# Loads of 4 MB instead of 2 MB in parts of a weight stream, another cut of its last 6 MB, and two stores issued by ScalarE

**Profile.** The page is one execution under the profiler, slowest core; times in us unless marked ns, Lnnn a source line. Parts: engine busy times, 40 slices in busy tenths (PEclk is TensorE's granted clock), DMA queues, the critical chain, the costliest instruction groups (busy, mean ns, idle before and its releaser), DMA issues.

```text
span 466.7 us, 5899 instructions; the slowest of 8 cores (464.6 to 466.7 us)
## 1 busy us (share of the span) xinstructions
PE 366.1 (78%) x2346; PEld 185.0 (40%) x2346; DVE 62.1 (13%) x199; ACT 68.4 (15%) x187; POOL 15.0 (3%) x26
## 2 busy tenths in 40 slices
PE   2988989899996799997787676676876686946695
PEld 2732326899992343332222221222322421322344
DVE  1300101110158921000000100000001300000001
ACT  2100001200175342111110010000200110000201
POOL 1000000000024400000000000000000000000000
PEclk9999999999997889999988899989889998999999
DMA  7999999999999999999999999999999999999995
GB/s 212 328 337 351 342 340 341 336 350 345 340 338 345 352 334 340 339 345 340 354 340 343 343 347 344 340 343 355 341 344 344 345 345 347 345 315 345 324 342 179
DMA packets 13538, 156.13 MB, mean 335 GB/s; under 512 B 1548, under 2 KB 2444, under 8 KB 4552
## 3 DMA queue, kind: packets, MB, share of 16 engines
q1 hardware_dynamic: 13004, 154.95, 97.1%
q10 hardware_dynamic: 508, 0.80, 0.6%
HBM read 154.85 MB, written 0.91 MB: 334 GB/s over the span
## 4 chain that ended last, share of the span: by engine, by line
DMA 52%; PE 28%; SPq 9%; issue 3%; DVE 3%; ACT 2%; another core or an unknown queue 1%; DVEq 0%; ACTq 0%
DMA w_sb<-stream 52%; PE psum L740 15%; SPq L389 9%; PE psum L712 8%; ACT hidden_room_sb L550 2%; PE psum L685 1%; DVE taps_sum_sb L1073 1%; PE psum L660 1%; DVE taps_sum_sb L1068 0%; PE psum L826 0%; PE psum L734 0%; PE psum L900 0%; PE psum L642 0%; DVE norm_room_sb L975 0%
## 5 line engine op out<-in xcount | busy, mean ns | idle before, releaser
L740 PE MATMUL psum<-w_sb,norm_room_sb 128*64 128x512 f32 (+2 forms) x640 | 141.3, 586 | 45.1 <-DMA w_sb<-stream 39.5
L740 PEld LDWEIGHTS psum<-w_sb,norm_room_sb 128*64 128x64 f32 x640 | 49.2, 144 | 127.3 <-issue 121.7
L740 PE MATMUL psum<-w_sb,hidden_room_sb 128*64 128x512 f32 x176 | 47.4, 683 | 15.6 <-DMA w_sb<-stream 15.3
L685 PE MATMUL psum<-w_sb,norm_room_sb 128*32 128x512 f32 (+1 forms) x576 | 53.8, 522 | 6.5 <-DMA w_sb<-stream 6.4
L712 PE MATMUL psum<-hidden_room_sb,w_sb 128*128 128x96 f32 x352 | 39.7, 275 | 0.0
L712 PEld LDWEIGHTS psum<-hidden_room_sb,w_sb 128*128 128x128 f32 x352 | 39.5, 192 | 0.4 <-issue 0.4
L685 PEld LDWEIGHTS psum<-w_sb,norm_room_sb 128*32 128x32 f32 x576 | 20.8, 109 | 38.1 <-issue 35.5
L740 PEld LDWEIGHTS psum<-w_sb,hidden_room_sb 128*64 128x64 f32 x176 | 15.3, 156 | 45.7 <-issue 45.7
L1135 DVE SCALAR_TENSOR_TENSOR w_sb<-psum,r_sb,norm_room_sb 128x512 f32<-128x512 f32 (+1 forms) x9 | 6.4, 706 | 159.9 <-PE psum L740 123.6
L900 PE MATMUL psum<-w_sb,hidden_room_sb 128*64 128x128 f32 (+2 forms) x182 | 21.9, 377 | 5.9 <-DMA w_sb<-stream 5.9
L660 PE MATMUL psum<-x_room_sb,w_sb 128*128 128x96 f32 x96 | 13.3, 301 | 8.9 <-DVE x_room_sb L960 8.7
(11 more groups left out here) (111 smaller groups left out, 135.9 us busy)
## 6 DMA issues: line engine op xcount, KB each, us to landing
w_sb<-stream SPq DMA_DIRECT2D x70, 2048.0 KB, 48.5
w_sb<-stream SPq DMA_DIRECT2D x13, 512.0 KB, 31.0
x_gains_sb<-x_gains ACTq DMA_DIRECT2D x1, 404.0 KB, 7.1
w_sb<-stream SPq DMA_DIRECT2D x1, 256.0 KB, 16.9
w_sb<-stream SPq DMA_DIRECT2D x2, 128.0 KB, 15.3
new_c<-h_c_sb SPq DMA_DIRECT2D x1, 256.0 KB
new_a<-ext_a_sb SPq DMA_DIRECT2D x1, 220.0 KB
par_sb<-par ACTq DMA_DIRECT2D x1, 192.0 KB, 12.8
```

The source lines that it names most:

```text
L685: mm = pe.matmul(psum[s * GROUP:(s + 1) * GROUP, EARLY_BANK[t] + g, 0:2 * width], xn[:, k, g * GROUP:(g + 1) * GROUP], weights(c, at + 2 * ...
L740: mm = pe.matmul(psum[half_rows(h), b, 0:rhs[h].shape[-1]], lhs[h], rhs[h], start=start, stop=stop)
```

**Starting point.**

| what | value |
|---|---|
| time, median of 3 | 469.52 us (469.39 to 470.01) |
| profiled execution: its own time | 468.7 us |
| its span, slowest core (core 0) | 466.7 us |
| spans of the 8 cores | 464.6 to 466.7 us |
| TensorE busy (core 0) | 366.1 us, 78% of the span |
| ScalarE, VectorE busy | 68.4 us, 62.1 us |
| HBM read, written (core 0) | 154.85 MB, 0.91 MB |
| mean rate over the span | 334 GB/s |
| granted TensorE clock, cores | 0.878 to 0.956 |

**Reference program.**

```python
for l in range(2):
    x = x + 0.5 * swiglu(rmsnorm(x, norm_g[l, 0]), ffn_w_in[l, 0], ffn_w_out[l, 0])
    h = rmsnorm(x, norm_g[l, 1])
    # l = 0: m = [gated 31-tap causal convolution + layer norm | gated 3-tap convolution], in and out projections
    # l = 1: m = causal means over windows 2/4/8/16, less h, times pool_w by channel group
    x = x + m
    x = x + 0.5 * swiglu(rmsnorm(x, norm_g[l, 2]), ffn_w_in[l, 1], ffn_w_out[l, 1])
y = rmsnorm(x, final_norm_g)
# returned beside y: the last rows of each mixer's input (new_a, new_b; new_c and old_c of the pooling mixer)
```

**Change tried.** Where TensorE is not far behind the stream, two neighbouring units of the ring are filled by one load of 4 MB (32 KB of each partition), issued when both units are free, and TensorE waits for all of it. The ring has nine units and a load doesn't wrap, so one unit in nine stays a load of its own. The stretch from column 51,200 to column 147,456 keeps 2 MB loads, as do the first loads and the spare one. Landings are counted by 12 semaphores in turn instead of one for each slot. The tail of 6 MB is cut in 13 pieces (1 MB at first, 128 KB for each of the last four) instead of 11 of 512 KB, one of 256 KB and two of 128 KB. The stores of new_c and old_c are issued by ScalarE between its two sums of squares, and the stores wait for the eighth of the 13 pieces instead of the eleventh of 14. VectorE waits for its last scaled columns ahead of the final reciprocal instead of behind it.

```diff
-RING, SLOT = 9, 2 * PAIR
+UNIT, RING = 2 * PAIR, 9
+LANDINGS = 12
...
-LOAD_AT = [0, *range(PAIR, CHUNK_AT[-1] + 1, SLOT)]
-LOADS = len(LOAD_AT) - 1
-SPARE_LOAD = LOAD_AT.index(CHUNK_AT[SPARE_CHUNK])
-TAIL_LOADS, TAIL_PIECES = 3, 11
-TAIL = LOADS - TAIL_LOADS
-TAIL_AT = [LOAD_AT[TAIL] + n * 2 * HALF for n in range(TAIL_PIECES)]
-TAIL_AT += [CHUNK_AT[-1] - n * RIGHT for n in (8, 4, 2, 0)]
-STORES_AFTER = TAIL_PIECES - 1
+SPARE_AT, END = CHUNK_AT[SPARE_CHUNK], CHUNK_AT[-1]
+TAIL_UNITS = 3
+TAIL_BEGIN = END - TAIL_UNITS * UNIT
+NARROW = CHUNK_AT[A_BASE] - 4 * UNIT, CHUNK_AT[LATE_FFN_BASE[1]] - 4 * UNIT
+EARLY_UNITS, LATE_UNITS = 2, 2
+
+def units_at(column, unit):
+
+    if column < PAIR + 2 * UNIT or NARROW[0] <= column < NARROW[1] or column >= TAIL_BEGIN:
+        return 1
+    room = NARROW[0] - column if column < NARROW[0] else TAIL_BEGIN - column
+    return min(EARLY_UNITS if column < NARROW[0] else LATE_UNITS, RING - unit % RING, room // UNIT)
+
+def plan():
+
+    loads, column, unit = [(0, 0, 1)], PAIR, 1
+    while column < END:
+        if column == SPARE_AT:
+            loads.append((column, None, 1))
+        else:
+            loads.append((column, unit, units_at(column, unit)))
+            unit += loads[-1][2]
+        column += loads[-1][2] * UNIT
+    return loads
+
+PLAN = plan()
+LOADS = len(PLAN)
+LOAD_AT = [column for column, _, _ in PLAN] + [END]
...
+TAIL_PIECES = (2048, 2048, 1536, 1024, 1536, 1024, 768, 768, 512, 256, 256, 256, 256)
+TAIL_AT = [TAIL_BEGIN + sum(TAIL_PIECES[:n]) for n in range(len(TAIL_PIECES) + 1)]
+STORES_AFTER = len(TAIL_PIECES) - 6
...
             def room(i):
 
-                if i != SPARE_LOAD and ring_order(i) >= RING:
-                    sp.wait_ge(w_used, used_with(ring_load(ring_order(i) - RING)))
+                column, unit, n = PLAN[i]
+                if i != SPARE_LOAD and unit + n > RING:
+                    sp.wait_ge(w_used, used_for(unit + n - 1 - RING))
...
-                fetch(LOAD_AT[i], LOAD_AT[i + 1]).then_inc(w_landed[load_slot(i)], 16)
+                fetch(LOAD_AT[i], LOAD_AT[i + 1]).then_inc(w_landed[i % LANDINGS], 16)
...
             sp.dma_start(a["new_b"], ext_b[:, :, :]).then_inc(stored, 16)
-            sp.wait_ge(hist_c_landed, 32)
-            for h in range(2):
-                sp.dma_start(a["old_c"][h], hist_c[h * ROWS + STEP:h * ROWS + HC, :]).then_inc(stored, 16)
-            sp.wait_ge(h_ready, 1)
-            sp.dma_start(a["new_c"], h_c[:, :]).then_inc(stored, 16)
             sp.wait_ge(y_second, 1)
...
                            accum_out=square_sum[:, 0:1]).then_inc(squared2, 1)
+            act.wait_ge(tail_landed[STORES_AFTER], 16)
+            act.wait_ge(h_ready, 1)
+            act.dma_start(a["new_c"], h_c[:, :]).then_inc(stored, 16)
+            act.wait_ge(hist_c_landed, 32)
+            for h in range(2):
+                act.dma_start(a["old_c"][h], hist_c[h * ROWS + STEP:h * ROWS + HC, :]).then_inc(stored, 16)
             act.wait_ge(w_used, CHUNKS)
...
+            dve.wait_ge(x2g_ready, 4)
             inverse(FINAL_NORM)
-            dve.wait_ge(x2g_ready, 4)
```

More of the change, by code:

```diff
@@ L150 @@
 CHUNK_AT = [sum(chunk_cols(c) for c in range(n)) for n in range(CHUNKS + 1)]
-LOAD_AT = [0, *range(PAIR, CHUNK_AT[-1] + 1, SLOT)]
-LOADS = len(LOAD_AT) - 1
-SPARE_LOAD = LOAD_AT.index(CHUNK_AT[SPARE_CHUNK])
-TAIL_LOADS, TAIL_PIECES = 3, 11
-TAIL = LOADS - TAIL_LOADS
-TAIL_AT = [LOAD_AT[TAIL] + n * 2 * HALF for n in range(TAIL_PIECES)]
-TAIL_AT += [CHUNK_AT[-1] - n * RIGHT for n in (8, 4, 2, 0)]
-STORES_AFTER = TAIL_PIECES - 1
-assert LOAD_AT[-1] == CHUNK_AT[-1] and LOAD_AT[TAIL] == TAIL_AT[0]
+SPARE_AT, END = CHUNK_AT[SPARE_CHUNK], CHUNK_AT[-1]
[21 more added lines that the diff above has]
+LOAD_AT = [column for column, _, _ in PLAN] + [END]
+SPARE_LOAD = LOAD_AT.index(SPARE_AT)
+TAIL = LOAD_AT.index(TAIL_BEGIN)
+TAIL_PIECES = (2048, 2048, 1536, 1024, 1536, 1024, 768, 768, 512, 256, 256, 256, 256)
+TAIL_AT = [TAIL_BEGIN + sum(TAIL_PIECES[:n]) for n in range(len(TAIL_PIECES) + 1)]
+STORES_AFTER = len(TAIL_PIECES) - 6
+assert TAIL_AT[-1] == END and {*LOAD_AT[TAIL:]} <= {*TAIL_AT}
 GAP = P
@@ L166, in load_of, with used_for @@
     return sum(at <= column for at in LOAD_AT) - 1
[L169 to L180, removed]
 def loads_begun_by(c):
     return [i for i in range(LOADS) if load_of(CHUNK_AT[c] - 1) < i <= load_of(CHUNK_AT[c + 1] - 1)]
-def used_with(i):
-    return next(c for c in range(CHUNKS) if CHUNK_AT[c + 1] >= LOAD_AT[i + 1]) + 1
+def used_for(unit):
+    i = next(i for i in range(LOADS) if i != SPARE_LOAD and PLAN[i][1] <= unit < PLAN[i][1] + PLAN[i][2])
+    end = PAIR if i == 0 else LOAD_AT[i] + (unit + 1 - PLAN[i][1]) * UNIT
+    return next(c for c in range(CHUNKS) if CHUNK_AT[c + 1] >= end) + 1
 def parts(lo, hi):
@@ L201, in place @@
     i = load_of(column)
-    return load_slot(i) * SLOT + column - LOAD_AT[i]
+    unit = RING if i == SPARE_LOAD else PLAN[i][1] % RING
+    return unit * UNIT + column - LOAD_AT[i]
 def build(nc, a):
@@ L212, in sem @@
             return ctx.enter_context(nc.semaphore(name))
-        w = sb("w", [P, (RING + 1) * SLOT])
+        w = sb("w", [P, (RING + 1) * UNIT])
         par = sb("par", [P, PARAMS])
@@ L252, in build @@
         rows = sb("rows", [2 * LATE_ROWS, HALF + LATE_ROWS * P])
-        spare_room = w[:, RING * SLOT:(RING + 1) * SLOT]
+        spare_room = w[:, RING * UNIT:(RING + 1) * UNIT]
         spread = [spare_room[:, i * HALF:(i + 1) * HALF] for i in range(LATE_ROWS)]
@@ L314, in half_cols @@
             return slice(h * HALF // 2, (h + 1) * HALF // 2)
-        w_landed = [sem(f"w_landed{i}") for i in range(RING + 1)]
+        w_landed = [sem(f"w_landed{i}") for i in range(LANDINGS)]
         x_landed, par_landed, rows_landed = sem("x_landed"), sem("par_landed"), sem("rows_landed")
@@ L633, in landed @@
                     if i < TAIL:
-                        pe.wait_ge(w_landed[load_slot(i)], 16 if i == SPARE_LOAD else 16 * (ring_order(i) // RING + 1))
+                        pe.wait_ge(w_landed[i % LANDINGS], 16 * (i // LANDINGS + 1))
             def tile(c, t):
```

**After the run.** The kernel needs nearly the same time, 0.17% less.

The changed kernel took 468.76 us (median of 22 runs, 467.61 to 470.73) beside 469.56 us for the kernel before (22 runs, 468.83 to 470.58): a ratio of 0.9983, with a 95% interval of 0.9975 to 0.9991, or 0.4 to 1.2 us less. The profiled execution of the changed kernel took 469.68 us, more than its median, so the two profiles can't be subtracted from each other to find these 0.8 us. They are good for what is the same in every core.

The account below looks back on a forecast made before the run. The prediction took the weight stream to bound the kernel, with TensorE following it. From 469.5 us it took 0.8 for the stream, 0.2 net at the end and 0.1 for the reciprocal: 468.4 us, range 466.6 to 470.4.

Parts of the forecast that it names:

- the stream: Weight stream: twenty pairs of 2 MB loads become 4 MB loads, 160 fewer packets per engine, 0.8 us less.
- the end: After the stream: 0.2 us net from last pieces against ScalarE's stores, and 0.1 us for the reciprocal.
- a gain of over 0.2%: Whole kernel: faster by over 0.2%, chance 0.5, beside 0.34 for within 0.2%.
- a start time of 5 ns for each packet: DMA stream: starting a packet costs 5 ns, estimated from 194 ns for 4 KB against four in 760 ns.
- TensorE at the tail: Before the tail: 4 MB at once, TensorE doesn't catch up, stores delay last pieces: 471 us; slower by over 0.2%, 0.16.
- The queue doesn't run dry: Load queue: loads take 39.7 us to land, so ring units coming free some 6 us late don't empty it.
- The last pieces of 128 KB: Tail: four last pieces bring back perhaps 0.5 us of TensorE's 1.97 us behind the last landing.
- The stores at ScalarE: Last microseconds: stores share the stream, issues (1.65 us for old_c) precede ScalarE's square; 0.2 us net gain with last pieces.
- The moved wait on VectorE: Final reciprocal: it no longer waits after it, 0.1 us less.

**Why the prediction was near in time, and which step was wrong.**

The prediction said 468.4 us, 1.1 us less than before; 468.76 us was measured, 0.8 us less. The time was near by luck: 0.8 of the 1.1 us were to come from the stream and 0.3 from the end, and in the runs the stream brought none and the new end 0.66 us. The forecast had held a gain of over 0.2% the likelier; 0.17% was measured.

**The main cause of the measured outcome.** The gain comes from the new end of the kernel and not from the larger loads. With the new end alone and all loads at 2 MB the kernel took 468.96 us beside 469.45 (ratio 0.9986, 0.9977 to 0.9995); with the 4 MB loads alone it took 469.69 us (1.0000, 0.9990 to 1.0009). Of the 0.66 us (0.0014 x 469.45) of the new end the traces show 0.30 to 0.35 us outright: the path from the last statistics matmul to the store of y is 1.89 us in all cores before and 1.54 to 1.59 us in all cores after. Ahead of it, TensorE ended 0.75 to 0.83 us after the last landing before and 0.57 or 0.58 with the cut of the tail alone, so up to 0.2 us more may come from the finer last pieces. That part isn't shown in the time: the cut alone had a ratio of 0.9999 (0.9989 to 1.0010) and the stores alone 0.9997 (0.9986 to 1.0008), intervals that leave room for 0.4 us or more either way.

**The stream: 0.8 us were forecast, none came.** The step took a start time of 5 ns for each packet, from loads with 4 KB rows beside loads with 16 KB rows (338 and 345 GB/s), and carried it on to rows of 32 KB. That a 32 KB row becomes one packet was right (13,538 packets before, 10,514 after). But a packet of 16 KB takes 762 ns and one of 32 KB 1524, which is 2 x 762: nothing is left to save there. The rate from 220 to 430 us was 343 to 345 GB/s by core before and 344 or 345 after, and the last packet of the stream ended at 459.3 us before and at 459.5 us with the 4 MB loads alone (means of the eight cores in one profile of each). Below 16 KB the term is real: the 4 KB packets of the tail took 192 to 197 ns, as the prediction had it. With each 2 MB load cut into two of 1 MB with 8 KB rows, a packet took 387 ns and the kernel 6.4 us more, 1.36%. The step that failed is thus the extension of a line beyond its last measured point. By the Trainium skill, "DMA: Bandwidth & Descriptors", section "Why small descriptors are slow (HBM only)", the engine's bus has a fixed overhead of some 3 cycles for each packet, which would leave a little to gain at every size. The trace agrees that smaller packets cost more up to 16 KB (767 to 787, 774 and 762 ns for 16 KB of data in packets of 4, 8 and 16 KB), not by the same amount for each packet, and shows no cost from 16 to 32 KB, within the few ns by which the cores differ (760 to 768, and 1520 to 1527).

**TensorE at the tail: named as the rival, and in part true.** The prediction's strongest way to the other side was that TensorE gets 4 MB at once and doesn't catch up in the tail. It does happen, in some cores, at a size that only cancels. The waits for the stream became half as many and twice as long (26 of up to 4.2 us, then 12 of up to 8.5 us). The granted clock from 220 to 430 us fell to 0.83 to 0.85 in all cores from 0.89 to 0.93 in six and 0.83 and 0.86 in two, and between 440 and 450 us TensorE was busy 10.00 of 10 us, where it had been 7.78 in the slowest core. It ended 0.57 to 2.62 us after the last landing, where the kernel before has 0.75 to 0.83. With the 4 MB loads alone, the two cores with a granted clock of 0.81 all through the tail ended 2.6 and 3.2 us after the last landing, the other six 0.8, and these two were the slowest. With the new end and 2 MB loads, four cores had the same 0.81 in the tail and TensorE kept up (0.63 to 0.86 us), so the low clock alone doesn't make this lag, and the large loads are part of it. With 6 MB loads the lag wins outright: TensorE ended up to 4.1 us after the last landing, and the ratio was 1.0042 (1.0020 to 1.0063). The prediction had no term for the clock.

**The queue doesn't run dry: right.** Between 220 and 430 us the DMA engines stayed busy all of the time (share 1.00 in nearly every core, before and after). From 430 to 450 us the rows of the windows show less with larger loads (share 0.95 to 0.98 after, 0.98 or 0.99 before), but a long packet at the edge of a window weighs on such a row: with each packet's time split at the edges, the share in each 5 us of that stretch is 0.99 or more in the mean of the eight cores, before and after, and this although SyncE waited up to 20 us for room before a 4 MB load.

**The last pieces of 128 KB: 0.5 us were forecast, at most 0.2 shown.** The forecast took TensorE to be 1.97 us behind the last landing. That reading was wrong: the wait it starts from is for a piece of 512 KB that ends 1,024 columns ahead of the end, and three smaller pieces landed while TensorE worked on. TensorE was 0.75 to 0.83 us behind the last landing, and 0.57 or 0.58 with the new cut alone, whose time showed nothing (ratio 0.9999). In the changed kernel even that is lost in the cores that lag: in four of the eight the trace shows no wait for the stream after 452 us.

**The stores at ScalarE: forecast as a cost (0.5 us from the last pieces less this cost was to leave 0.2 us), measured as a gain of 0.23 to 0.28.** With the stores moved alone, their issues (1.41 us for old_c) ended 1.56 us ahead of ScalarE's square in the slowest core, so nothing waited for them, and the root behind the statistics matmul came 0.45 to 0.50 us after it in all eight cores instead of 0.73. Why ScalarE answers that matmul faster once it has issued stores shortly before wasn't found. SyncE being free at that moment is not the reason: with the 4 MB loads alone and the stores at SyncE, it had issued the last of them 2 us before in one core, and the root still came 0.77 us after the matmul (0.73 at full clock).

**The moved wait on VectorE: 0.1 us forecast, 0.07 measured** (0.34 to 0.27 us from reciprocal to scaling).

**What stays open.** When two 2 MB loads were issued in the place of each 4 MB load, under one wait, the ratio was 1.0020 (1.0004 to 1.0037), worse than the changed kernel's 0.9983. So at equal waits one large load was better than two, by more than the noise, and the zero of the 4 MB loads may be a gain and a loss that cancel. The averages lean that way: with the 4 MB loads alone the span, over all cores and runs, was 466.35 us beside 466.65 before, but that of the slowest core 467.68 beside 467.59. The gain isn't in the packets. Whether the number of loads costs anything by itself is open: the run meant to tell it, with each load cut in two of 64 partitions, met a much larger cost of its own.

**What to carry to other kernels.**

Take the duration of a packet at each size from the trace before making loads larger: if twice the size takes twice the time, a larger load brings nothing and makes its user wait longer and in one piece. Where a consumer follows a stream closely, look at what it does with the clock and how far behind it is when the stream ends, core by core, as the slowest core sets the time. Before counting a wait as the wait for the last landing, look which piece it is for: here it was one that ended 1,024 columns ahead. Read the fixed path behind the last matmul in all cores: 0.3 us there can be seen in a trace when the time of runs can't resolve it.

**What was not expected of the hardware.**

A load of 64 partitions with 16 KB rows is far slower for its bytes than one of 128: packets took 996 to 1,193 ns, by core, instead of 762, and a kernel with its 2 MB loads cut that way took 707.44 us beside 471.32. A DMA that ScalarE issues shortly before the last norm went along with an answer of ScalarE to TensorE's semaphore that was 0.27 or 0.28 us faster at equal clock (0.73 to 0.45 us at full clock, 0.77 to 0.50 at 0.81). Beside full clock and half of it, the trace's clock records hold a granted clock of 0.81 for tens of us (426 to 467 us in core 4 with the 4 MB loads alone, TensorE busy 19.1 of 20 us from 430 to 450), and 56 matmuls that took 3.28 us at full clock took 3.91 there. And two 2 MB loads issued back to back and awaited together were slower (1.0020) than one load of 4 MB (0.9983).
